# mLSTM head normalisation in pairs, rows turned by head pairs, and the sums of the first norm moved

### What does this kernel compute?

```python
# layer 0, mixer: 8 mLSTM heads of 64, both directions, and 8 attention heads
h = h_f + flip(h_b)                    # each is num / max(|den|, exp(-m))
mu = h.mean(-1, keepdims=True)
var = jnp.mean(jnp.square(h - mu), -1, keepdims=True)
h = ((h - mu) * lax.rsqrt(var + EPS)).reshape(bsz, s_len, W_A)
h = h * norm_g.astype(f32) * jax.nn.sigmoid(om.astype(f32))
...
y = jnp.concatenate([h.astype(u.dtype), o], axis=-1) @ w_out
# around it
x = layer_norm(ALPHA * x + g1 * y, ln[0], ln[1])
x = layer_norm(ALPHA * x + g2 * channel(x * (1 + sc2) + sh2), ln[2], ln[3])
```

### What does the change do?

The head normalisation is done for two heads at a time: scaling at h = 2, 4, 6 and the mean at h = 3, 5, 7, each ahead of VectorE's wait for the products of that head. The centring of the first four heads comes at h = 7; the fourth pair is done after the loop. The norm weight is no longer multiplied into the gate over all tokens, but is a column used as the scale of ScalarE's copy of the turned rows. Roots, reciprocals and the last products go by four heads, and the rows are turned by head pairs, one feature block at a time. TensorE takes one `proj` part ahead of the loop, and runs the attention half of blocks 0 and 1 inside it; the attention half of block 6 and a part of blocks 0 and 1 come between the turns. In the first norm GpSimd shifts x of blocks 4 to 7 only, VectorE subtracts the mean from z of blocks 2 and 3, and TensorE takes GpSimd's sums after block 7, between the moments of block 6 and those of block 7.

```diff
-        SHIFTED = (range(2, KB), (), range(3, KB), range(2, KB))
+        SHIFTED = (range(4, KB), (), range(3, KB), range(2, KB))
...
-        MBANK = (5, 7, 0, 1, 2, 3, 5, 0)
-        HTURN = (4, 6, 4)
+        MBANK = (5, 7, 0, 1, 2, 3, 6, 0)
+        HBANK = 4
+        MEAN_BANK = (4, 6, 6, 6)
@@ ScalarE
-                if h in (2, 6):
+                if h in (1, 5):
...
-            for c in range(C):
-                act.wait_ge(S("hcatT_mm"), C + c + 1)
-                nc.scalar.activation(hT0[:, 0:4, c * P:(c + 1) * P],
-                                     ps[:, HTURN[c], :].rearrange("p (j t) -> p j t", j=4), ACT.Copy) \
+            for j in range(4):
+                act.wait_ge(S("hcatT_mm"), C + j + 1)
+                nc.scalar.activation(hT0[:, j, :], ps[:, HBANK, 0:T], ACT.Copy, scale=normg[:, j:j + 1]) \
                     .then_inc(S("hT_ready"), 1)
@@ VectorE: half_scaled and half_mean become pair_scaled and pair_mean, with 2 heads for 4
-                ada_rest(1)
+                if h < 7:
+                    ada_rest(2 if h == 1 else 1)
+                if h in (2, 4, 6):
+                    pair_scaled(h // 2 - 1)
+                elif h >= 3:
+                    pair_mean((h - 3) // 2)
                 if h == 7:
-                    v.wait_ge(S("om_ready"), 1)
-                    step(V.tensor_tensor(toko, toko, wide(normg, 1, C), ALU.mult))
+                    half_centered(0)
                 v.wait_ge(S("num_mm"), h + 1)
...
-                if h == 4:
-                    half_scaled(0)
-                elif h == 5:
-                    half_mean(0)
-            half_centered(0)
-            half_scaled(1)
-            half_mean(1)
+            pair_scaled(3)
+            pair_mean(3)
             half_centered(1)
...
+            for a in range(2):
+                cs = slice(12 * a, 12 * a + 12)
+                v.wait_ge(S("h_moments_act"), a + 3)
+                step(V.reciprocal(hm[:, cs], hv[:, cs]))
+                step(V.tensor_tensor(hf[:, cs, :], hf[:, cs, :], wide(hm[:, cs], 2, HD), ALU.mult))
+                part = slice(256 * a, 256 * a + 256)
+                step.done(V.tensor_tensor(hcat[:, :, part]..., hsum[:, 4 * a:4 * a + 4]..., toko[:, :, part]...,
+                          ALU.mult), S("hcat_ready"), a + 1)
@@ TensorE
             def moments(ln, *blocks):
                 for b in blocks:
-                    first = b == 0 or (ln, b) == (3, SUMMED[3])
+                    first = b == (0 if SUMMED[ln] == 0 else SUMMED[3] if ln == 3 else KB - 2)
...
-                elif SUMMED[ln] and b == KB - 2:
+                elif SUMMED[ln] and b == KB - 1:
+                    moments(ln, KB - 2)
                     sums(ln)
-                elif SUMMED[ln] and b == KB - 1:
-                    moments(ln, KB - 2, KB - 1)
+                    moments(ln, KB - 1)
...
             mlstm_scores(0)
+            proj(7, 2)
             for h in range(HA):
                 if h + 1 < HA:
                     mlstm_scores(h + 1)
                 mlstm_values(h)
-                if h < 6:
-                    proj(7 + (h + 2) // 4, (h + 2) % 4)
-                elif h == 6:
-                    pe.wait_ge(S("tok_free"), 9)
-                    mixo(0, KB // 2, KB)
+                if h < 5:
+                    proj(7 + (h + 3) // 4, (h + 3) % 4)
+                elif h < 7:
+                    if h == 5:
+                        pe.wait_ge(S("tok_free"), 9)
+                    mixo(h - 5, KB // 2, KB)
-            for b in range(1, 6):
+            for b in range(2, 6):
                 if b == 5:
                     pe.wait_ge(S("num_ready"), 2 * HA)
                 mixo(b, KB // 2, KB)
-            for c in range(C):
-                pe.wait_ge(S("hcat_ready"), c + 1)
-                if c == 2:
-                    pe.wait_ge(S("hT_ready"), 1)
-                turn_out(hcat, c, HTURN[c])
-            pe.wait_ge(S("hT_ready"), 3)
+            pe.wait_ge(S("num_ready"), 2 * HA)
+            pe.wait_ge(S("hcat_ready"), 1)
+            turn_heads(0)
+            mixo(6, KB // 2, KB - 2)
+            pe.wait_ge(S("hT_ready"), 1)
+            turn_heads(1)
+            mixo(6, KB - 2, KB)
+            pe.wait_ge(S("hcat_ready"), 2)
+            pe.wait_ge(S("hT_ready"), 2)
+            turn_heads(2)
+            mixo(0, 0, 2)
+            pe.wait_ge(S("hT_ready"), 3)
+            turn_heads(3)
+            mixo(1, 0, 2)
+            pe.wait_ge(S("hT_ready"), 4)
             for b in range(KB):
-                if b >= 6:
-                    pe.wait_ge(S("dev_ready"), b - 3)
+                if b == KB - 1:
+                    pe.wait_ge(S("dev_ready"), 4)
                     mixo(b, KB // 2, KB)
-                mixo(b, 0, KB // 2).then_inc(S("y_mm"), 1)
+                mixo(b, 2 if b < 2 else 0, KB // 2).then_inc(S("y_mm"), 1)
                 after_block(0, b, 1)
```

More of the change, by code:

```diff
@@ L209, in build @@
         qkg = wa.take(640)
-        normg = wa.take(512)
+        normg = wa.take(4)
         hsum = qaT_flat.rearrange("p (h c d) -> p h c d", h=HA, c=C)
@@ L565, in _ @@
             gp.dma_start(cst[:, 0, :, :, :], i["c0n0"]).then_inc(S("misc_in"), 16)
-            gp.dma_start(normg, i["mlstm_g"].partition_broadcast(P)).then_inc(S("misc_in"), 16)
+            gp.dma_start(normg, i["mlstm_g"]).then_inc(S("misc_in"), 16)
             gp.wait_ge(S("u_ready"), 1)
@@ L852, in _ @@
             nc.scalar.activation(toko, toko, ACT.Sigmoid).then_inc(S("om_ready"), 1)
-            root_table()
             for a in range(2):
+                if a:
+                    root_table()
                 act.wait_ge(S("h_moments"), a + 1)
@@ L857, in _ @@
                     .then_inc(S("h_moments_act"), 1)
-            act.wait_ge(S("h_moments"), 3)
-            nc.scalar.activation(hvar, hvar, ACT.Sqrt, bias=epsc, scale=1.0 / HD).then_inc(S("h_moments_act"), 1)
+            for a in range(2):
+                hv = hvar[:, 4 * a:4 * a + 4, :]
+                act.wait_ge(S("h_moments"), a + 3)
+                nc.scalar.activation(hv, hv, ACT.Sqrt, bias=epsc, scale=1.0 / HD).then_inc(S("h_moments_act"), 1)
             act.wait_ge(S("ctx_stored"), 16 * 5)
-            for c in range(C):
-                act.wait_ge(S("hcatT_mm"), C + c + 1)
-                nc.scalar.activation(hT0[:, 0:4, c * P:(c + 1) * P],
-                                     ps[:, HTURN[c], :].rearrange("p (j t) -> p j t", j=4), ACT.Copy) \
+            act.wait_ge(S("misc_in"), 16 * 7)
+            for j in range(4):
+                act.wait_ge(S("hcatT_mm"), C + j + 1)
+                nc.scalar.activation(hT0[:, j, :], ps[:, HBANK, 0:T], ACT.Copy, scale=normg[:, j:j + 1]) \
                     .then_inc(S("hT_ready"), 1)
@@ L1311, in residual_in @@
                 if b in SHIFTED[ln]:
-                    v.wait_ge(S("ax_ready"), ax_count(ln, "shifted", b - first))
+                    v.wait_ge(S("ax_ready"), ax_count(ln, "shifted", b - SHIFTED[ln][0] + 1))
                 for grp in range(2):
@@ L1325, in residual_in @@
                     v.wait_ge(S("mean_mm"), 2 * ln + 1)
-                    step.done(V.tensor_scalar(stdr[:, :], ps[:, 6, 0:T], float(KB), None, ALU.mult),
+                    step.done(V.tensor_scalar(stdr[:, :], ps[:, MEAN_BANK[ln], 0:T], float(KB), None, ALU.mult),
                               S("dev_ready"), DEV * ln + 1)
@@ L1561, in _, with pair_scaled @@
             hsqf = hsq.rearrange("p h c d -> p (h c) d")
-            def half_scaled(a):
-                hs, us = slice(4 * a, 4 * a + 4), slice(24 * a, 24 * a + 24)
+            def pair_scaled(a):
+                hs, us = slice(2 * a, 2 * a + 2), slice(12 * a, 12 * a + 12)
                 step(V.tensor_copy(den3[:, hs, :], num[:, hs, :, HD]))
@@ L1570, in half_scaled, with pair_mean @@
                 step(V.tensor_tensor(numf[:, us, :], numf[:, us, :], wide(den[:, us], 2, HD), ALU.mult))
-            def half_mean(a):
-                hs, cs = slice(4 * a, 4 * a + 4), slice(12 * a, 12 * a + 12)
+            def pair_mean(a):
+                hs, cs = slice(2 * a, 2 * a + 2), slice(6 * a, 6 * a + 6)
                 step(V.tensor_tensor(hsum[:, hs], num[:, hs, 0:3, 0:HD], num[:, hs, 3:6, 0:HD], ALU.add))
@@ L1607, in _ @@
                               S("num_ready"), 2 * h + e + 1)
-                if h == 4:
-                    half_scaled(0)
-                elif h == 5:
-                    half_mean(0)
-            half_centered(0)
-            half_scaled(1)
-            half_mean(1)
-            half_centered(1)
[L1616 to L1622, removed]
-            for c in range(C):
-                step.done(V.tensor_tensor(hcat[:, c, 0:512].rearrange("p (h d) -> p h d", d=HD), hsum[:, :, c, :],
-                                          toko[:, c, :].rearrange("p (h d) -> p h d", d=HD), ALU.mult),
-                          S("hcat_ready"), c + 1)
+            pair_scaled(3)
+            pair_mean(3)
```

(29 more changed lines are left out.)

### What did one profiled run look like?

How to read it: one execution, slowest core, us unless ns; L and a number is a source line. 1 busy time by engine, 2 the same in 40 slices (tenths; PEclk the granted TensorE clock), 3 DMA queues, 4 the chain that set the end, 5 groups by cost and what they waited for, 6 DMA issues and landing times. The chain is left out here.

```text
span 1631.6 us, 23824 instructions
## 1 busy us (share of the span) xinstructions
PE 1516.3 (93%) x8787; PEld 1368.4 (84%) x8787; DVE 1259.0 (77%) x1649; ACT 797.4 (49%) x1064; POOL 335.5 (21%) x412
## 2 busy tenths in 40 slices
PE   4999889779999997999999898889999999999996
PEld 1768776479999996998776796889999999999994
DVE  6868767578888796886787755688888888888884
ACT  1222213153333225444677533567766767767763
POOL 1201002630001003002898035000111001110003
PEclk9999988889999998999999799999999999999998
DMA  9525324236567542324221026679999999999960
GB/s 383 192 95 167 129 91 139 105 131 224 213 230 276 204 152 78 130 104 142 88 94 65 1 104 247 226 290 376 351 386 344 350 374 358 387 346 350 367 252 39
DMA packets 50197, 349.91 MB, mean 214 GB/s; under 512 B 6000, under 2 KB 6400, under 8 KB 22480
## 3 DMA queue, kind: packets, MB, share of 16 engines
q1 hardware_dynamic: 31392, 278.88, 44.6%
q0 software_dynamic: 18304, 68.56, 12.4%
q10 hardware_dynamic: 432, 1.57, 0.2%
HBM read 335.48 MB, written 13.50 MB: 214 GB/s over the span
## 5 line engine op out<-in xcount | busy, mean ns | idle before, releaser
L1986 DVE TENSOR_TENSOR arena_r<-arena,arena_r 128x2816 fp32r<-128x2816 f32 x132 | 406.0, 3090 | 53.6 <-ACT arena_r L1116 52.2
L2809 PE MATMUL ps<-arena_r,uT_r 128*128 128x352 f32 (+1 forms) x1188 | 367.3, 309 | 0.0
L1116 ACT ACTIVATE arena_r<-arena 128x2816 fp32r<-128x2816 f32 x132 | 337.4, 2556 | 54.0 <-PE ps L2809 52.3
L2809 PE MATMUL ps<-arena_r,zT_r 128*128 128x352 f32 x1408 | 347.1, 327 | 5.3 <-DVE uT_r L2084 3.9
L2474 PE MATMUL ps<-sqT_r,arena_r 128*128 128x384 f32 x963 | 258.1, 339 | 8.3 <-DVE uT_r L1655 8.3
L2809 PEld LDWEIGHTS ps<-arena_r,zT_r 128*128 128x128 f32 x1408 | 247.6, 189 | 5.7 <-DVE arena_r L1986 5.7
L2809 PEld LDWEIGHTS ps<-arena_r,uT_r 128*128 128x128 f32 x1188 | 224.9, 189 | 0.0
L2474 PEld LDWEIGHTS ps<-sqT_r,arena_r 128*128 128x128 f32 x963 | 177.0, 190 | 8.8 <-issue 8.8
L2809 PE MATMUL ps<-arena_r,spare_r 128*128 128x256 f32 x968 | 177.8, 285 | 3.8 <-DVE arena_r L1986 3.8
L2474 PE MATMUL ps<-arena_r,arena_r 128*128 128x384 f32 x848 | 161.1, 342 | 7.6 <-DVE arena_r L1856 5.6
L2474 PEld LDWEIGHTS ps<-arena_r,arena_r 128*128 128x128 f32 x848 | 150.0, 191 | 10.9 <-DVE arena_r L1856 6.3
(11 more groups left out here) (461 smaller groups left out, 2511.6 us busy)
## 6 DMA issues: line engine op xcount, KB each, us to landing
arena<-in_w_moe SPq DMA_DIRECT2D x132, 1408.0 KB, 8.0
arena<-in_w_up SPq DMA_DIRECT2D x22, 1024.0 KB, 5.2
zT<-in_w_adav POOLq DMA_DIRECT2D x32, 512.0 KB, 4.6
arena<-in_w_xbc SPq DMA_DIRECT2D x12, 1024.0 KB, 4.8
arena<-in_w_down SPq DMA_DIRECT2D x8, 1408.0 KB, 6.2
spare<-in_w_adav POOLq DMA_DIRECT2D x20, 512.0 KB, 5.2
sqT<-in_w_adav POOLq DMA_DIRECT2D x16, 512.0 KB, 3.8
arena<-in_w_z SPq DMA_DIRECT2D x8, 1024.0 KB, 4.8
```

The costliest lines, as they stand in the source:

```text
L1116: nc.scalar.activation(whi[s % PAIRS], slot(s % MRING), ACT.Copy) \
L1986: V.tensor_tensor(wlo[s % PAIRS], slot(s % MRING), whi[s % PAIRS].bitcast(F32), ALU.subtract) \
L2809: m = M.matmul(out, a, b, start=first and n == 0, stop=last and n == 2)
```

### How long did it take before?

| | before |
|---|---|
| median of 3 runs | 1635.18 us |
| lowest, highest | 1632.68, 1636.88 us |
| profiled execution: its time, its span | 1633.3 us, 1631.6 us |
| mean granted TensorE clock | 0.963 |
| busy: TensorE, its weight load, VectorE | 93%, 84%, 77% |
| busy: ScalarE, GpSimd | 49%, 21% |

### What was expected?

TensorE and its partners on the way to the first norm were taken to bound the kernel. Terms of 9 + 2.8 + 7.5 made 19 us sooner, for a forecast of 1616 us, range 1611 to 1624.

### Did it help?

The edit saved 1.5% of the run time.

The changed kernel took 1610.43 us (median of 4 runs, 1606.49 to 1616.36), the kernel before 1634.82 us (4 runs beside them). The ratio is 0.9854, with a 95% interval of 0.982 to 0.9888: faster by 24.4 us. The profiled execution took 1609.39 us, with a span of 1607.7 us.

A forecast was written before the change was run, and what follows sets the result against it.

The forecast's parts named there:

- Head 4: Loop: VectorE's four-head scaling holds TensorE and halves its speed behind; pairs save 2.8 + 5.7 = 8.5 us.
- The norm: First norm: four GpSimd shifts end sums 2.8 us sooner; block 7 inside TensorE's wait gives 7.5 us.
- The stretch ahead of block 0: Loop to norm: filled waits give 4 us, 3.9 us of work moves ahead; first mean about 9 us sooner.
- The rival of slow pairs: Loop heads 2, 4, 6: pair steps overrun, clock falls, 17 us more, norm's gain lost, near 1642 us; slower: chance 0.03.
- Passing to the end: Behind the first norm: what follows waits for it, so time won before should pass to the end, 19 us.

The follow-up runs named there:

- the second trace: The changed kernel run once more with nothing altered, against the kernel before: 1610.55 us beside 1633.69 us (ratio 0.9851).

### Why the gain came, and why the forecast was a little low

The forecast was 1616 us, in a range of 1611 to 1624; the kernel took 1610.43 us, 0.6 us under the range. The direction and the places were right, and one term was too small.

The main cause of the 24.4 us is that TensorE waits far less for VectorE and GpSimd between the first head of the mLSTM loop and the end of the first norm, and so keeps its full clock nearly all the way. From the scores of head 0 to the FFN's first matmul the kernel before took 140.1 us and the changed one 115.3 us, in two traces alike; 14.4 us of the difference lie ahead of the norm and 10.3 us in it. In windows of PE over just this stretch, first before, then after, as many instructions are busy for 14.9 us less, at a granted clock of 0.98 for 0.85, and TensorE is idle for 9.9 us less:

```profile
196.11:336.20 140.09, 113.52 (x466) 0.85 0.32 105
193.65:308.98 115.33, 98.65 (x466) 0.98 0.39 128
```

So the larger part of the gain is the same work done at a higher clock. Over whole executions the changed kernel had a mean granted clock of 0.971 to 0.977 in all eight, the kernel before 0.960 to 0.969. Shorter windows place it, before:

```profile
196.00:204.00 8.00, 5.83 (x32) 0.85 0.01 2
204.00:214.00 10.00, 10.00 (x39) 0.61 0.19 57
238.00:257.00 19.00, 15.75 (x57) 0.64 0.17 55
266.00:281.00 15.00, 15.00 (x45) 0.89 0.80 230
```

and after, the same stretches of time (the changed kernel is a little further on in its work):

```profile
196.00:204.00 8.00, 8.00 (x49) 1.00 0.19 66
204.00:214.00 10.00, 8.50 (x52) 1.00 0.62 204
238.00:257.00 19.00, 18.13 (x93) 1.00 0.65 193
266.00:281.00 15.00, 15.00 (x52) 1.00 0.46 145
```

The columns are the stretch, its length, busy time with the count, the granted clock as a share of 2.4 GHz, DMA share and GB/s; 0.5 would be the lower level, 1.2 GHz, all through.

- **Head 4: right.** The forecast put 8.5 us on the four-head scaling, 2.8 us of wait and 5.7 us of half speed behind it. From the scores of head 5 to the products of head 7 the change took 22.2 us for 30.3 us: 8.2 us. With only the first four heads' steps cut into pairs, the products of head 7 started 7.3 us sooner. The price of 5.7 us is that of one trace: behind the same 3.15 us wait, scores of head 6 to scores of head 7 took 13.0 us in two traces and 11.5 us in two others, so 5.7 or 4.2 us over an undisturbed head.
- **The norm: right, and its total of 10.3 us to a tenth by luck.** It put 2.8 us on sums that end sooner through fewer shifts and 7.5 us on what follows them. From the first z to the FFN the change saved 10.3 us, and so did the norm's part put in alone (1623.17 us beside 1632.88). In the traces the sums came 3.2 us sooner behind z, and what follows took 4.5 us for 11.6, so 7.1 us: two errors of 0.4 us cancel. The two edits are not worth these amounts one by one. The order alone saved 8.7 us, and the four shifts added 1.6 us only, because TensorE then waits 1.37 us for VectorE's z of block 7, which stands behind a subtraction of FFN weights of 3.05 us.
- **The stretch ahead of block 0: mis-sized, the step that failed.** The forecast counted the waits there (2 us at head 0, 2.1 us at the turns) and set nearly the same amount of TensorE work, 3.9 us moved ahead, against them, so that z would come 9 us sooner in all. It came 14.4 us sooner. It had charged half clock only to head 4 and put that behind the other waits at nothing, without a reason. But the wait at head 0 was followed by half clock too: from the scores of head 1 to those of head 2 were 11.6 us, where an undisturbed head takes 7.3, so 4.3 us. From the products of head 7 to z the change took 21.2 us for 24.5 us with 4 entries of products (1.3 us) more in it, so 4.5 us where the forecast had 2.1; of that, 1.7 us is the 40 entries behind the loop, which took 14.85 us at a granted 0.89 before and 13.17 us in three other traces at full clock. The wait of 1.15 us at head 3, 0.35 us before, took back 0.8 us. In all, the first heads gave 5.6 us for the forecast's 2, head 4 8.2 for 8.5 and the stretch behind the loop 4.5 for 2.1; less the 3.9 us of work that did move ahead, that is 14.4 us. With TensorE's loop order put back in the changed kernel, the 2.06 us and the slow part came back, and the kernel took 1616.52 us for 1610.55 us. The 1.7 us have no such run: in two of the traces with unchanged code there (order of the sums alone, pairs alone) these entries ran at full clock, and TensorE then waited 2.90 us for the rows instead of 1.21. While VectorE's rows come that late, the 1.7 us only turn into a wait.
- **The rival of slow pairs: it did not come.** The pair steps do overrun VectorE's idle time, but TensorE's waits ahead of the scores of heads 4 and 6 grow to 0.50 and 0.49 us only, and the clock stays at 1.00. The one longer wait, 1.15 us ahead of the scores of head 3, comes behind the two modulation steps that VectorE takes in one head (5.0 us in a row, 205.24 to 210.27), and did not lower the clock either. The rival's 1642 us holds only its three losses of 8.5 us on top of 1616; with the norm's gain lost as well, as it says, it would have been near 1652.
- **Gains pass on only together.** Pairs alone leave 3.8 us by the FFN and TensorE's loop order alone 1.6 us, since TensorE then waits 2.90 and 5.48 us for the rows at the turns. With the norm's 10.4 us that makes 15.8 us; the whole is 24.8, so 9 us are left. By the medians the three give 6.6, 1.6 and 9.7 us, the whole 24.4, and 6.5 us are left. I put this remainder on rows that come sooner: 8.5 us behind VectorE's last copy of products for the first half, where all rows took 13.9 us. That shorter chain of rows was not run by itself, so its share is argued, not shown, and stands as the remainder of a sum whose terms depend on each other.
- **Passing to the end: right.** The medians moved by 24.4 and 23.1 us in the two comparisons, for 24.8 us at the FFN's start. Behind it code that is the same but for the order of the third norm's sums took 1293.8 to 1300.0 us in eight traces, 3.3 us more in the changed kernel's first trace than in the trace of before, and a few microseconds either way can't be assigned.

### What carries over to other kernels?

Price a wait of TensorE with what runs behind it: look at the durations of the next few microseconds of its work against the same instructions elsewhere in the trace, for every wait in the stretch and not for the longest alone. When an engine's work is moved ahead of a wait, ask which later wait that work used to cover; the same reordering was worth 1.6 us while rows came late and 6 us once they came in time. A reduction over partial results that another engine adds up should be taken late in TensorE's order, behind all products that don't need it: that alone was worth 8.7 us in the first norm (7.5 us by the medians), and nothing in the third, which took 38.0 us in either order. When one partner has been made faster, look which wait ends last now: here it was z of the last block, behind work for the FFN, which started only 10.7 us after that z; the other order was not tried.

### What did the runs show of the hardware?

**The clock falls behind some waits of 2 us, and not the same in each run.** In unchanged code, one and the same wait of 1.88 to 1.89 us near 101 us went with a granted clock of 0.76 to 0.88 between 98 and 112 us in seven traces, and of 1.00 in one, the changed kernel's first:

```profile
98.00:112.00 14.00, 11.39 (x57) 1.00 0.21 76
```

Its projection part took 2.86 us there, in the second trace 5.48 us. The wait of 2.06 us at head 0 was followed by half clock in all five traces that have it, the one of 3.15 us in all four, for 13.0 us of work in two of them and 11.5 us in the others. Within the heads, waits of 0.35 to 1.15 us were not. But a fall needs no long wait: behind the small products of head 7 the granted clock was 0.53 between 267 and 270 us in the trace of before, and 0.59 between 265 and 268 us in that of the norm's part alone, where the longest wait since the products of head 6 was 0.36 us. Why there and not in the others stays open. The Trainium skill, TensorE: Matmul & The Clock Gate, section "What's actually happening", says that the clock has just these two levels, and that how many matmuls run at the lower one at a kernel's start differs between runs of one kernel. The traces show such a difference in the middle of a kernel: 12 matmuls took 2.86 us or 5.48 us behind equal waits.

**GpSimd and VectorE hold each other up.** Most of GpSimd's adds of 128x384 take 0.99 to 1.01 us, but 2.92 us where VectorE subtracts a 128x2048 tile of FFN weights. The changed kernel's DVE, beside POOL's add from 290.02 to 292.94 us:

```profile
289.01 3.08 DVE L1645 TENSOR_TENSOR arena_r<-arena,arena_r 128x2048 fp32r<-128x2048 f32 x1 [1.25 <-ACT arena_r L876]
```

VectorE's instruction is also longer than the 2.29 us that it takes later, in the FFN: it starts at 289.01, and GpSimd's add ahead of it ends at 289.94. Likewise VectorE's modulation step of 1.22 us takes 2.02 us beside GpSimd's shifts (at 279.55). The Trainium skill, SBUF — State Buffer, section "SBUF: two separate sides", says that the two engines share a pair of ports under a lock that is held for a whole instruction; the trace agrees, with 1.9 us of delay on one add. Both kernels pay it: the kernel before twice 1.9 us in its sums, the changed one once, and besides 1.0 and 0.2 us on two adds of 1.98 and 1.19 us.
